# Odd mixer of a two-block transformer: attention in head pairs, score products alternating between the row halves, one projection unit between a pair's stages

### Which function is being tuned?

```python
def odd_mixer(h, w_qkv, rel_bias, w_out, rows):
    bsz, s_len, _ = h.shape
    q, k, v = jnp.split(h @ w_qkv, 3, axis=-1)
    ...
    return neighbourhood_attention(q, k, v, rel_bias, rows) @ w_out
...
    def row_fn(args):
        q_r, r = args
        rs = jnp.clip(r - kh // 2, 0, rows - kh)
        k_rows = lax.dynamic_slice_in_dim(kg, rs, kh, axis=1)
        v_rows = lax.dynamic_slice_in_dim(vg, rs, kh, axis=1)
        k_win = k_rows[:, :, col_idx]
        v_win = v_rows[:, :, col_idx]
        ...
        s = jnp.einsum('bchd,bacwhd->bhcaw', q_r, k_win, preferred_element_type=jnp.float32) * scale
        s = s + bias.transpose(0, 2, 1, 3)[None].astype(jnp.float32)
        p = jax.nn.softmax(s.reshape(bsz, h, GRID_W, kh * kw), axis=-1)
        p = p.reshape(s.shape).astype(v.dtype)
        return jnp.einsum('bhcaw,bacwhd->bchd', p, v_win)
...
        if layer % 2 == 0:
            x = x + even_mixer(h, even_w_in[i], a_q_norm[i], a_k_norm[i], b_sink[i],
                               even_w_out[i], rope1, rope_axial)
        else:
            x = x + odd_mixer(h, odd_w_qkv[i], c_rel_bias[i], odd_w_out[i], rows)
```

### What does the change do?

The attention of the odd mixer goes by pairs of heads, in a written order of steps that all engines read. A pair's twelve score products alternate between the even head (rows 0 to 63) and the odd head (rows 64 to 127), each head in a PSUM bank of its own. Between a pair's scores and its transposes lie one projection unit and the values of the pair before. GpSimd scales the even head's probabilities, ScalarE the odd head's. The outputs go over the query slots and their low parts, and the output units read them there. The second value chunk is projected ahead of the last query and key chunks. The first half of output unit 0 runs between the scores of pair 6 and the values of pair 5, its second half behind the scores of pair 7.

```diff
-        def tok_unit(pe, n, half, banks, ready=None, done=None, between=None):
+        def tok_unit(pe, n, half, banks, ready=None, done=None, between=None, parts=(0, 1), src=None):

             slot = n % RING
-            pe.wait_ge(w_lo_ready, n + 1)
+            hi, lo = src or (h_hi, h_lo)
+            if 0 in parts:
+                pe.wait_ge(w_lo_ready, n + 1)
             a, b = tok_view(w_hi[slot]), tok_view(w_lo[slot])
-            for tb in range(TB):
+            for tb in parts:
                 for k in range(4):
                     kk = 4 * half + k
                     if ready is not None and tb == 0:
                         ready(pe, kk)
                     last = three(pe.matmul, PS[:, banks[tb], :],
-                                 h_hi[:, kk, tb * P:(tb + 1) * P], h_lo[:, kk, tb * P:(tb + 1) * P],
+                                 hi[:, kk, tb * P:(tb + 1) * P], lo[:, kk, tb * P:(tb + 1) * P],
                                  a[:, k, :], b[:, k, :], kk == 0, kk == KC - 1)
                 if done is not None and tb == 0:
                     last.then_inc(done, 1)
                 if between is not None and tb == 0:
                     between(pe)
-            last.then_inc(w_released, 1)
+            if 1 in parts:
+                last.then_inc(w_released, 1)
...
+            def pe_pair_scores(self, pe, j):
+
+                if j:
+
+                    pe.wait_ge(self.max_ready, 2 * j)
+                heads = (2 * j, 2 * j + 1)
+                for tb, (at, n, _) in enumerate(self.spans()):
+                    o = [PS[:, g % 2, at:at + n] for g in heads]
+                    q = [self.q(g, tb) for g in heads]
+                    k = [[z[:, 0:n] for z in self.k(g)] for g in heads]
+                    for a in range(2):
+                        pe.matmul(o[a], q[a][0], k[a][0], start=True, stop=False)
+                    for a in range(2):
+                        pe.matmul(o[a], q[a][1], k[a][0], start=False, stop=False)
+                    for a in range(2):
+                        m = pe.matmul(o[a], q[a][0], k[a][1], start=False, stop=True)
+                m.then_inc(self.scores, 2)
+
+            def by_pool(self, g):
+
+                return g % 2 == 0
+
+            def pe_pair_turn(self, pe, j):
+                pool = sum(self.by_pool(g) for g in range(2 * j + 2))
+                pe.wait_ge(self.pool_scaled, pool)
+                if 2 * j + 2 > pool:
+                    pe.wait_ge(self.scaled, 2 * j + 2 - pool)
+                for g in (2 * j, 2 * j + 1):
+                    self.pe_blocks(pe, g)
...
-            def scale(self, eng, g):
+            def scale(self, eng, g, done):
                 eng.wait_ge(self.inverse, g + 1)
                 for tb in range(TB):
                     p = p_sb[:, g % 2, tb * S:(tb + 1) * S]
                     m = eng.tensor_scalar(p, p, rinv[:, g, tb:tb + 1], None, ALU.mult)
+                m.then_inc(done, 1)
+
+            def act_scale(self, act, g):
+                act.wait_ge(self.inverse, g + 1)
+                for tb in range(TB):
+                    p = p_sb[:, g % 2, tb * S:(tb + 1) * S]
+                    m = act.activation(p, p, ACT.Copy, scale=rinv[:, g, tb:tb + 1])
                 m.then_inc(self.scaled, 1)
...
+            def act_out(self, act, pair):
+                act.wait_ge(self.out_ready, 2 * pair + 2)
+                for rows, src in self.halves(pair):
+                    m = act.activation(self.out_hi[rows, pair, :], src, ACT.Copy)
+                m.then_inc(self.hi, 1)
...
+            def dve_out(self, dve, pair):
+                dve.wait_ge(self.hi, pair + 1)
+                for rows, src in self.halves(pair):
+                    m = dve.tensor_tensor(self.out_lo[rows, pair, :], src, self.out_hi[rows, pair, :].bitcast(F32),
+                                          ALU.subtract)
+                m.then_inc(self.lo, 1)
+
+            def pe_pair(self, pe, what, j):
+                if what == "scores":
+                    self.pe_pair_scores(pe, j)
+                elif what == "turn":
+                    self.pe_pair_turn(pe, j)
+                elif what == "values":
+                    self.pe_values(pe, 2 * j)
+                    self.pe_values(pe, 2 * j + 1)
+
+            def act_pair(self, act, what, j):
+                if what == "exp":
+                    self.act_exp(act, 2 * j)
+                    self.act_exp(act, 2 * j + 1)
+                    if not self.by_pool(2 * j + 1):
+                        self.act_scale(act, 2 * j + 1)
+                elif what == "hi":
+                    self.act_turned(act, 2 * j)
+                    self.act_turned(act, 2 * j + 1)
+                elif what == "out_hi":
+                    self.act_out(act, j)
+
+            def dve_pair(self, dve, what, j):
+                if what == "max":
+                    self.dve_max(dve, 2 * j)
+                    self.dve_max(dve, 2 * j + 1)
+                elif what == "exp":
+                    self.dve_inverse(dve, 2 * j)
+                    self.dve_inverse(dve, 2 * j + 1)
+                elif what == "lo":
+                    self.dve_turned(dve, 2 * j)
+                    self.dve_turned(dve, 2 * j + 1)
+                elif what == "out_lo":
+                    self.dve_out(dve, j)
+
+            def pool_pair(self, pool, what, j):
+                if what == "exp":
+                    for g in (2 * j, 2 * j + 1):
+                        if self.by_pool(g):
+                            self.scale(pool, g, self.pool_scaled)
...
-                            lambda g: bias_flat[:, g], (2, 3), out_steps=(9, 10, 11, 13, 15, 17, 19, 21),
-                            out_banks=(4, 5, 6, 7, 4, 5, 4, 5), by_pool=True, rows_reversed=True, inputs_free=first_unit["odd_in"] + 12)
+                            lambda g: bias_flat[:, g], (2, 3), rows_reversed=True,
+                            out=(QK_hi[:, 0:KC, :], T_r))
...
-                       odd_qk(0, 2, 6, 3), odd_qk(8, 2, 7, 4), odd_qk(0, 3, 6, 6), odd_qk(8, 3, 7, 7), odd_v(1, 6, (8, 9))])
-        att_odd.values_after[4] = lambda pe: odd_in.wait_read(pe, 10)
+                       odd_qk(0, 2, 6, 3), odd_qk(8, 2, 7, 4), odd_v(1, 6, (6, 7)), odd_qk(0, 3, 6, 8), odd_qk(8, 3, 7, 8)])
...
-        odd_out = OutProj("odd_out", io["odd_w_out"][0], att_odd.ready, n_ffn2_1.x_ready, 1, ((6, 7), (0, 1)))
+        odd_out = OutProj("odd_out", io["odd_w_out"][0], att_odd.ready, n_ffn2_1.x_ready, 1, ((6, 7), (0, 1)),
+                          src=(QK_hi[:, 0:KC, :], T_r))
...
-        ODD = [("unit", n) for n in range(3)]
-        for s in range(9):
-            ODD += [("att", s), ("unit", 3 + s)]
-        ODD += att(9, 15) + [("out", 0)] + att(15, 19) + [("out", 1)] + att(19, 23) + [("out", 2), ("out", 3)]
-
-        ODD_NEEDS = {0: 2, 4: 4, 5: 5, 8: 7, 12: 9}
+        def steps(text):
+
+            return [(what, int(n)) for what, n in (x.split("-") for x in text.split())]
+
+        ODD = steps("split_hi-2 split_lo-2 unit-0 split_hi-3 split_lo-3 unit-1 split_hi-4 split_lo-4 unit-2 "
+                    "scores-0 max-0 split_hi-5 exp-0 split_lo-5 unit-3 split_hi-6 split_lo-6 unit-4 turn-0 split_hi-7 hi-0 lo-0 split_lo-7 unit-5 "
+                    "scores-1 max-1 split_hi-8 exp-1 split_lo-8 unit-6 values-0 out_hi-0 turn-1 "
+                    "scores-2 out_lo-0 max-2 hi-1 split_hi-9 lo-1 exp-2 split_lo-9 unit-7 values-1 out_hi-1 turn-2 "
+                    "scores-3 out_lo-1 max-3 hi-2 split_hi-10 lo-2 exp-3 split_lo-10 unit-8 values-2 out_hi-2 turn-3 "
+                    "scores-4 out_lo-2 max-4 hi-3 split_hi-11 lo-3 exp-4 split_lo-11 unit-9 values-3 out_hi-3 turn-4 "
+                    "scores-5 out_lo-3 max-5 hi-4 split_hi-12 lo-4 exp-5 split_lo-12 unit-10 split_hi-13 split_lo-13 unit-11 values-4 out_hi-4 turn-5 "
+                    "scores-6 out_lo-4 max-6 hi-5 lo-5 exp-6 first-0 values-5 out_hi-5 turn-6 "
+                    "scores-7 out_lo-5 max-7 hi-6 lo-6 exp-7 out-0 values-6 out_hi-6 turn-7 hi-7 out_lo-6 lo-7 "
+                    "out-1 values-7 out_hi-7 out_lo-7 out-2 out-3")
+
+        ODD_NEEDS = {("scores", 0): 2, ("scores", 2): 4, ("values", 0): 5, ("scores", 4): 7, ("values", 4): 8, ("scores", 6): 10}
...
                 if what == "unit":
                     odd_in.pe(pe, n)
-                elif what == "att":
-                    if n in ODD_NEEDS:
-                        odd_in.wait_read(pe, ODD_NEEDS[n])
-                    att_odd.pe(pe, n)
+                elif what == "first":
+
+                    odd_out.pe(pe, n, parts=(0,))
                 elif what == "out":
-                    if n == 0:
-
-                        pe.wait_ge(att_odd.lo, 4)
-                    odd_out.pe(pe, n, following=n_ffn2_1 if n == 3 else None)
+                    odd_out.pe(pe, n, following=n_ffn2_1 if n == 3 else None, parts=(1,) if n == 0 else (0, 1))
+                else:
```

(79 more changed lines are left out.)

### What does the profiler show before the change?

How to read it: one execution, slowest core, us unless ns; L and a number is a source line. 1 busy time by engine, 2 the same in 40 slices (tenths; PEclk the granted TensorE clock), 3 DMA queues, 4 the chain that set the end, 5 groups by cost and what they waited for, 6 DMA issues and landing times.

```text
span 1445.1 us, 23036 instructions
## 1 busy us (share of the span) xinstructions
PE 1383.6 (96%) x9219; PEld 1268.6 (88%) x9219; DVE 925.4 (64%) x1254; ACT 656.9 (45%) x848; POOL 148.7 (10%) x140
## 2 busy tenths in 40 slices
PE   7999999899999999999999899999989898899996
PEld 7999987689999999999989699999878886899995
DVE  6555576778655575555665576555669548776667
ACT  6343452655434353434554654343355333454552
POOL 1100005028100000000033400000022300000000
PEclk9999999999999999999999999999999879999998
DMA  8665543226656546655453156555334223465550
GB/s 270 207 193 183 180 148 115 77 61 195 207 174 191 186 149 203 195 180 185 148 187 123 57 190 200 178 188 189 117 119 138 96 73 124 139 203 175 179 198 29
DMA packets 164309, 229.44 MB, mean 159 GB/s; under 512 B 3923, under 2 KB 133202, under 8 KB 164128
## 3 DMA queue, kind: packets, MB, share of 16 engines
q1 hardware_dynamic: 162064, 221.33, 47.2%
q0 software_dynamic: 2096, 7.36, 1.8%
q10 hardware_dynamic: 96, 0.02, 0.0%
HBM read 227.65 MB, written 1.05 MB: 158 GB/s over the span
## 4 chain that ended last, share of the span: by engine, by line
PE 88%; DVE 7%; ACT 2%; issue 1%; POOL 0%; DMA 0%; ACTq 0%; DVEq 0%
PE ps L341 28%; PE ps L342 26%; PE ps L343 26%; PE ps L1125 1%; PE ps L1963 1%; DVE w_lo L283 1%; PE ps L1761 1%; PE ps L521 1%; PE ps L381 0%; DVE h_lo L557 0%; PE ps L382 0%; PE ps L383 0%; ACT w_hi L275 0%; POOL p_sb L1215 0%; PE ps L401 0%
## 5 line engine op out<-in xcount | busy, mean ns | idle before, releaser
L283 DVE TENSOR_TENSOR w_lo<-raw,w_hi 128x2048 fp32r<-128x2048 f32 x208 | 485.1, 2334 | 173.8 <-ACT w_hi L275 173.7
L341 PE MATMUL ps<-h_hi,w_hi 128*128 128x256 f32 x1904 | 541.4, 284 | 0.1
L342 PE MATMUL ps<-h_hi,w_lo 128*128 128x256 f32 x1904 | 539.9, 284 | 0.0
L343 PE MATMUL ps<-h_lo,w_hi 128*128 128x256 f32 x1904 | 539.9, 284 | 0.0
L275 ACT ACTIVATE w_hi<-raw 128x2048 fp32r<-128x2048 f32 x208 | 397.0, 1911 | 273.5 <-PE ps L343 273.3
L341 PEld LDWEIGHTS ps<-h_hi,w_hi 128*128 128x128 f32 x1904 | 366.5, 192 | 3.4 <-issue 1.1
L342 PEld LDWEIGHTS ps<-h_hi,w_lo 128*128 128x128 f32 x1904 | 366.5, 193 | 1.8
L343 PEld LDWEIGHTS ps<-h_lo,w_hi 128*128 128x128 f32 x1904 | 366.5, 192 | 0.0
L341 PE MATMUL ps<-w_hi,gu_hi 128*128 128x512 f32 x400 | 156.2, 391 | 0.0
L342 PE MATMUL ps<-w_hi,gu_lo 128*128 128x512 f32 x400 | 156.2, 391 | 0.0
L343 PE MATMUL ps<-w_lo,gu_hi 128*128 128x512 f32 x400 | 155.6, 389 | 0.0
(11 more groups left out here) (294 smaller groups left out, 1544.3 us busy)
## 6 DMA issues: line engine op xcount, KB each, us to landing
raw<-in_ffn_w_up_dram SPq DMA_DIRECT2D x44, 1024.0 KB, 5.4
raw<-in_ffn_w_down_dram SPq DMA_DIRECT2D x44, 1024.0 KB, 4.9
raw<-in_ffn_w_gate_dram SPq DMA_DIRECT2D x43, 1024.0 KB, 5.4
raw<-in_w_up_dram SPq DMA_DIRECT2D x22, 1024.0 KB, 5.0
raw<-in_w_in_dram SPq DMA_DIRECT2D x14, 1024.0 KB, 5.3
raw<-in_odd_w_qkv_dram SPq DMA_DIRECT2D x12, 1024.0 KB, 5.1
raw<-in_w_down_dram SPq DMA_DIRECT2D x11, 1024.0 KB, 4.9
raw<-in_even_w_in_dram SPq DMA_DIRECT2D x6, 1024.0 KB, 5.1
```

The costliest lines, as they stand in the source:

```text
L283: dve.tensor_tensor(w_lo[slot][:, :], raw[slot][:, :], w_hi[slot][:, :].bitcast(F32), ALU.subtract).then_inc(w_lo_ready, 1)
L341: mm(o, ahi, bhi, start=first, stop=False)
L342: mm(o, alo, bhi, start=False, stop=False)
L343: return mm(o, ahi, blo, start=False, stop=last)
```

### How long did it take before?

| | before |
|---|---|
| median of 3 runs | 1447.1 us (1447.07 to 1449.15) |
| the profiled execution's own time, and its span | 1446.88 us, 1445.1 us |
| mean granted TensorE clock | 0.976 |
| TensorE busy | 1383.6 us (96%) |
| VectorE, ScalarE, GpSimd busy | 925.4, 656.9, 148.7 us |
| chain that ended last, by engine | TensorE 88%, VectorE 7%, ScalarE 2% |

### Did it help?

New time over old: 0.9873, so faster.

The kernel after takes 1430.88 us (median of 4 runs, 1429.1 to 1431.21). Against the kernel before, run beside it, the ratio is 0.9873 with a 95% interval of 0.9851 to 0.9895: about 17 us faster. The profiled execution spans 1429.1 us against 1445.1.

The account below looks back on a forecast made before the run. TensorE was taken to set the end where the change acts. Clock -2.7, overlapping score products -5, switches -2 and waits -0.5 summed to -10 us, giving 1437 us from 1447.1, range 1430 to 1444.

Parts of the forecast that it names:

- score products on two row halves together: Sixteen heads' score products: if the two halves run together, up to half of 14.6 us is saved; 5 us taken.
- fewer switches between kinds of product: TensorE in the odd mixer: a new kind's first product starts its successor 0.22 us later, not 0.12; once per pair, -2 us.
- low granted clock behind the last projection unit: Attention steps from 794 to 830 us: output units fill them, so the low clock goes, -2.7 us.
- TensorE's waits: Odd mixer's attention: 5.5 us of waiting in all against the 6.0 us idle now, -0.5 us.
- the waiting that the change would add: 1 to 1.5 us in two middle steps, four to five waits of 0.5 us behind the last unit, 5.5 us in all.
- a ScalarE chain of 6.1 us: Behind a pair's scores, in order: two transposed evictions 1.2 us, weight split 1.9, four exponentials 2.0, two scalings about 1.0.
- little slack: ScalarE's 6.1 us stand against a unit of 24 products, 5.5 us, and two heads' values, leaving little room.
- The bad case of the forecast: Products do not overlap, eight pair stages each wait 2 us for softmax, clock falls: about 1451 us; slower by over 0.2%: 0.07.

### Why was the prediction right in its direction and too small?

The kernel got 17 us faster (1430.88 us; ratio 0.9873), where 1437 us and 10 us of gain were forecast. The largest single cause is that the score products of a pair's two heads, which lie on the two row halves, run together: a pair's twelve products take 0.90 us, as long as one head's six took, so sixteen heads take 7.2 us instead of 14.4. With a product of all rows between the two heads of a pair, so that they could not overlap, the kernel took 1439.92 us and the mixer 8.9 us more, 2.1 us of it by the inserted products and some 0.6 us by a spell of low clock. Even so the mixer was 6.6 us shorter than before: the other half of the gain comes from the rest of the change, the new order of the stages above all. In the mixer, by the trace:

| part | forecast | measured |
|---|---|---|
| score products on two row halves together | -5 | -7.1 (14.39 to 7.25, both at full clock) |
| fewer switches between kinds of product | -2 | -1.4 (values 2 x 0.81 to 1.44 us, eight pairs) |
| low granted clock behind the last projection unit | -2.7 | -2.6 of TensorE's time |
| TensorE's waits | -0.5 | -4.0 (6.60 to 2.61) |
| sum | -10 | -15.1 of 15.5 |

- **The step that failed is the waiting that the change would add.** The forecast put 5.5 us of waits against the 6.0 us that left: 1 to 1.5 us in each of two middle steps and four or five of 0.5 us behind the last unit. They were 2.0 us: 0.55 and 0.08 in middle steps, 0.69, 0.34 and 0.37 behind the last unit. So the waits shrank by 4.0 us, not by 0.5. The forecast held a ScalarE chain of 6.1 us against a unit of 5.5 us and two heads' values, saw little slack, and let VectorE's weight split delay the evictions further. ScalarE's timeline of one middle step of the kernel after shows that the chain had about that length and was done in time:

```profile
757.25 1.09 ACT L1269 ACTIVATE pt_hi<-ps 128x512 fp32r<-128x512 f32 x2
758.23 1.92 ACT L275 ACTIVATE w_hi<-raw 128x2048 fp32r<-128x2048 f32 x1
760.03 0.50 ACT L1239 ACTIVATE p_sb<-s_sb,negm 128x256 f32<-128x256 f32 x1
760.43 0.20 ACT L1239 ACTIVATION_READ_ACCUMULATOR p_sb<-s_sb,negm 128x1 f32 x1
760.52 0.50 ACT L1239 ACTIVATE p_sb<-s_sb,negm 128x256 f32<-128x256 f32 x1
...
762.33 0.91 ACT L1260 ACTIVATE p_sb<-p_sb,rinv 128x256 f32<-128x256 f32 x2 [0.23 <-DVE rinv L1247]
...
766.43 1.09 ACT L1269 ACTIVATE pt_hi<-ps 128x512 fp32r<-128x512 f32 x2
```

  These instructions overlap: an exponential and its read last 0.50 + 0.20 us, and the next exponential starts 0.49 us after the first. The chain from the evictions to the end of the scalings took 763.24 - 757.25 = 6.0 us. TensorE's work beside it was longer than the forecast counted: from the start of one pair's scores at 757.17 to the transposes at 765.37 it had 8.2 us without a wait, 0.9 of scores, 5.9 of a unit and 1.4 of values. So ScalarE had 2.1 us to spare, not "little slack", and the next evictions started at 766.43, when their transposes were done. What ended last was GpSimd's scaling of the even head, which the forecast did not price: at 765.29, 0.08 us ahead of these transposes. The waits of 0.55, 0.08, 0.34 and 0.37 us ended with that scaling, and the one of 0.69 us with GpSimd's low part of the last key chunk.

  What work between the stages is worth was shown by taking it away: with half an output unit moved out from between the scores and the transposes of pair 6 the mixer took 2.1 us more and the kernel 1433.24 us. How much of the shorter waits is due to ScalarE scaling the odd heads, where GpSimd scaled all of them before, was not tried by itself and stays open.
- **The overlap was right in kind and sized too low.** The forecast took 5 us of a possible 7.3, and 7.1 us came. Of these 0.9 us went into waits: TensorE waited 2.6 us in the mixer, and 1.7 us with the overlap taken away.
- **The low clock was right, but the order of the stages alone does not ensure it.** The trace after shows 1.00 where 0.91 stood. With the products of all rows between the heads and otherwise the same order it fell to a mean of 0.57 from 806 to 810 us. Keeping the clock up was also tried by itself: with 20 products that nothing reads in two waits of the kernel before, the clock stayed up and the kernel took 1445.43 us, ratio 0.9978 (0.9967 to 0.9989), 1.84 us less in the mixer: 2.6 us of TensorE's time saved, and a later wait of 0.83 us added.
- **The switches were about right**, 1.4 us in the values for 2.
- The order of the projection chunks has a part in the shorter waits. With the second value chunk last again the values of pair 4 waited 2.90 us and the mixer grew by 2.05 us.
- With the waiting alone put right the forecast's own terms would have given -13.7 us, 1433.4 us. The whole gain of the mixer, 15.5 us, gives 1431.6 us. The 2.9 us from there to the 1428.7 us that the ratio gives, just below the range of 1430 to 1444, belong to no step of the change that the traces show: outside the mixer the program is the same, and its profiled executions differ by up to 5.5 us.
- The bad case of the forecast, 1451 us, does not follow from its terms as they stand: eight waits of 2 us in place of 6.0 us, less 2 us of switches, give 1455 us.

### What carries over to other kernels?

Where two small products use different halves of TensorE's rows, issue them alternately, each into a bank of its own: here a pair took as long as one, and most of the gain reached the end because TensorE was what the stage waited for. Before calling slack little, set the chains of all other engines against all the work that stands between the two stages: here that was 8.2 us where the forecast counted 6.9, and the engine that ended last, GpSimd, was not the one that was added up. Spread short dependent steps among long independent units rather than leave them for the end, where they wait for each other and may bring the clock down as well.

### What did the runs show of the hardware?

- Products of one row half can start ahead of products of the other half that stand before them in the program. With the six products of the even head issued ahead of the six of the odd head, the odd head's first three ran beside the even head's last three (block 1.25 us, where alternating products took 0.90 and products kept apart by one of all rows 1.79). Why the odd head's first product did not start sooner than that is open.
- GpSimd's scaling of a head (two rows) took 1.83 us alone and 3.87 us while VectorE wrote a unit's low part (2.27 us, both inputs in SBUF). GpSimd's rows of the kernel after, a middle step and one behind the last unit, and VectorE's row beside the first:

```profile
761.42 3.87 POOL L1253 TENSOR_SCALAR p_sb<-p_sb,rinv 128x256 f32<-128x256 f32 x2 [3.48 <-DVE rinv L1247]
...
803.95 1.83 POOL L1253 TENSOR_SCALAR p_sb<-p_sb,rinv 128x256 f32<-128x256 f32 x2 [4.10 <-DVE rinv L1247]
```

```profile
762.22 2.27 DVE L283 TENSOR_TENSOR w_lo<-raw,w_hi 128x2048 fp32r<-128x2048 f32 x1
```

  That is 2.04 us more, about the length of the VectorE instruction. It made GpSimd the last to end ahead of a middle step's transposes (761.42 + 3.87 = 765.29, transposes at 765.37). The Trainium skill (SBUF — State Buffer, Who interferes with whom) says that a VectorE instruction with two SBUF inputs contends with a GpSimd instruction that reads SBUF; the trace agrees.
- The length of a wait did not tell whether the granted clock would fall. It fell behind waits of 1.72 and 0.83 us in the kernel before, and in the kernel after with a product of all rows between a pair's heads, whose longest wait was 0.69 us; it stayed at 1.00 behind a wait of 2.90 us with the second value chunk projected last, and behind 0.7, 2.2 and 0.9 us within 7 us with output unit 0 run whole behind the last scores. What decided it is open.
